# Halo gate product of a ConvFFN: a quarter of the inputs per 32 columns with 256 moving columns, in place of half the inputs with 128

### Which function is being tuned?

```python
D_MODEL, SEQ, D_FF, CONV_WIDTH = 1024, 512, 2816, 3

def conv_ffn(h, w_up, conv_w, conv_b, w_down):
    S_ = h.shape[1]
    gate, val = jnp.split(h @ w_up, 2, axis=-1)
    gp = jnp.pad(gate, ((0, 0), (CONV_WIDTH - 1, 0), (0, 0)))
    conv = conv_b
    for t in range(CONV_WIDTH):
        conv = conv + conv_w[t] * gp[:, t:t + S_]
    return (jax.nn.silu(conv) * val) @ w_down

def reference(x, ...):
    y = dilated_attention(x, attn_w_in, attn_w_out)
    x = layer_norm(ALPHA * x + y, ln_g[0, 0], ln_b[0, 0])
    f = conv_ffn(x, ffn_w_up[0], ffn_conv_w[0], ffn_conv_b[0], ffn_w_down[0])
    return layer_norm(ALPHA * x + f, ln_g[0, 1], ln_b[0, 1])
```

### What does the change do?

Each group of 32 columns now takes a quarter of the 1024 inputs and all 256 features of the chunk. A chunk's halo gate is thus 8 products of 256 moving columns instead of 16 of 128, and the four groups hold four partial sums of the same gates. The stored halo tile grows from 128 to 256 columns. `pick` loses its distinction between feature halves, so the sum over the groups becomes two products with ones and zeros, one for each 128 features, in place of one product for both.

```diff
-    pick = np.zeros((P, 2, CONV - 1))
+    pick = np.zeros((P, CONV - 1))
     for q in range(4):
         for t in range(CONV - 1):
-            pick[32 * q + HALO - CONV + 1 + t, q // 2, t] = 0.0 if core == 0 else 1.0
+            pick[32 * q + HALO - CONV + 1 + t, t] = 0.0 if core == 0 else 1.0
...
-            edge = ft("edge", [P, 2, P])
+            edge = ft("edge", [P, 2, CW])
...
                 w = cols(raw(FFN_AT["gate", c]))
-                for i in range(KT // 2):
+                for i in range(KT // 4):
                     for q in range(4):
-                        k, f = (q % 2) * (KT // 2) + i, q // 2
-                        last = mm(bank[32 * q:32 * q + 32, EDGE_BANK + c % 2, 0:P], x1h[:, k, :], w[:, k, f * P:(f + 1) * P],
-                                  start=i == 0, stop=i == KT // 2 - 1, skip_group_check=True)
+                        k = q * (KT // 4) + i
+                        last = mm(bank[32 * q:32 * q + 32, EDGE_BANK + c % 2, 0:CW], x1h[:, k, :], w[:, k, :],
+                                  start=i == 0, stop=i == KT // 4 - 1, skip_group_check=True)
                 last.then_inc(edge_done, 1)
...
                 pe.wait_ge(edge_stored, c + 1)
-                mm(b[:, :, 0:CONV - 1], edge[:, c % 2, :], pick[:, :].rearrange("p (f n) -> p f n", f=2),
-                   start=True, stop=True, skip_group_check=True).then_inc(up_turned, 1)
+                for f in range(2):
+                    last = mm(b[:, f, 0:CONV - 1], edge[:, c % 2, f * P:(f + 1) * P], pick[:, :],
+                              start=True, stop=True, skip_group_check=True)
+                last.then_inc(up_turned, 1)
...
             def store_edge(c):
                 sc.wait_ge(edge_done, c + 1)
-                act_(edge[:, c % 2, :], bank[:, EDGE_BANK + c % 2, 0:P], ACT.Copy).then_inc(edge_stored, 1)
+                act_(edge[:, c % 2, :], bank[:, EDGE_BANK + c % 2, 0:CW], ACT.Copy).then_inc(edge_stored, 1)
```

More of the change, by code:

```diff
@@ L175, in core_tables @@
             turn[32 * q + t, q // 2, t] = 1.0
-    parts = [np.vstack([c, c]), np.vstack([s, -s]), *masks, pick.reshape(P, 2 * (CONV - 1)), turn.reshape(P, 2 * HALO)]
+    parts = [np.vstack([c, c]), np.vstack([s, -s]), *masks, pick, turn.reshape(P, 2 * HALO)]
     return np.concatenate(parts, axis=1).astype(np.float32)
@@ L184 @@
 T_HALO = T_M0 + WIN
-T_TURN = T_HALO + 2 * (CONV - 1)
+T_TURN = T_HALO + CONV - 1
 T_ALL = T_TURN + 2 * HALO
@@ L207, in layer @@
         convp = sb("convp", [P, 4 * FT])
-        pick = sb("pick", [P, 2 * (CONV - 1)])
+        pick = sb("pick", [P, CONV - 1])
         stats = sb("stats", [P, 2, G, H])
```

### What did one profiled run look like?

How to read it: one execution, slowest core, us unless ns; L and a number is a source line. 1 busy time by engine, 2 the same in 40 slices (tenths; PEclk the granted TensorE clock), 3 DMA queues, 4 the chain that set the end, 5 groups by cost and what they waited for, 6 DMA issues and landing times.

```text
span 345.1 us, 7648 instructions; the slowest of 8 cores (343.3 to 345.1 us)
## 1 busy us (share of the span) xinstructions
PE 323.1 (94%) x3326; PEld 262.6 (76%) x3326; DVE 183.1 (53%) x370; ACT 100.9 (29%) x196; POOL 33.3 (10%) x44
## 2 busy tenths in 40 slices
PE   0899998999999999999999999999899999999991
PEld 0699997878888888888877898999766766666660
DVE  0034466728395475919887567889336231122134
ACT  1001344121123213121536467777301311111110
POOL 1011110213122121213020000000001000000001
PEclk9999999999999999999999999999999999999998
DMA  6999999992715245160649999999388999999951
GB/s 121 358 303 323 320 330 299 307 324 112 245 42 204 80 165 175 72 239 7 245 133 292 311 341 338 338 331 353 126 280 300 291 315 338 342 338 339 342 200 30
DMA packets 13096, 85.87 MB, mean 249 GB/s; under 512 B 1604, under 2 KB 2116, under 8 KB 3464
## 3 DMA queue, kind: packets, MB, share of 16 engines
q1 hardware_dynamic: 12904, 85.26, 74.2%
q10 hardware_dynamic: 160, 0.13, 0.1%
HBM read 85.12 MB, written 0.26 MB: 247 GB/s over the span
## 4 chain that ended last, share of the span: by engine, by line
PE 68%; issue 23%; DVE 3%; DMA 3%; ACT 1%; POOL 0%; SPq 0%; POOLq 0%; DVEq 0%; ACTq 0%
PE bank L435 9%; PE bank L437 8%; PE bank L436 8%; PE bank L484 7%; PE bank L463 7%; PE bank L594 4%; PE bank L468 4%; PE bank L601 4%; PE bank L603 3%; PE bank L602 3%; DMA raw_a<-in_w_qk 3%; PE bank L670 2%; PE bank L578 2%; PE bank L579 2%; PE bank L529 1%
## 5 line engine op out<-in xcount | busy, mean ns | idle before, releaser
L435 PE MATMUL bank<-xth,wh 128*128 128x512 f32 x128 | 51.6, 403 | 1.3 <-issue 1.3
L437 PE MATMUL bank<-xth,wl 128*128 128x512 f32 x128 | 49.9, 390 | 0.0
L436 PE MATMUL bank<-xtl,wh 128*128 128x512 f32 x128 | 49.9, 390 | 0.0
L601 PE MATMUL bank<-wh,yh 128*68 128x128 f32 x192 | 40.4, 243 | 2.3 <-DVE yl L1062 2.2
L1194 POOL TENSOR_TENSOR krot<-krot 128x512 f32<-128x512 f32 (+1 forms) x23 | 24.1, 1049 | 142.6 <-DVE krot L983 142.6
L603 PE MATMUL bank<-wh,yl 128*68 128x128 f32 x192 | 37.0, 225 | 0.0
L602 PE MATMUL bank<-wl,yh 128*68 128x128 f32 x192 | 37.0, 225 | 0.0
L463 PE MATMUL bank<-raw_a,xw 128*64 128x128 f32 x384 | 25.6, 288 | 10.1 <-DMA raw_a<-in_w_qk 10.1
L463 PEld LDWEIGHTS bank<-raw_a,xw 128*64 128x64 f32 x384 | 22.2, 144 | 13.9 <-issue 13.9
L1138 DVE TENSOR_SCALAR cv<-bank,convp 128x64 f32<-128x64 f32 x22 | 6.6, 340 | 48.3 <-PE bank L741 48.3
L1062 DVE TENSOR_TENSOR yl<-bank,yh 128x272 fp32r<-128x272 f32 (+1 forms) x32 | 25.3, 800 | 12.4 <-ACT yh L870 12.3
(11 more groups left out here) (127 smaller groups left out, 518.4 us busy)
## 6 DMA issues: line engine op xcount, KB each, us to landing
raw_a<-in_w_qk SPq DMA_DIRECT2D x23, 1024.0 KB, 8.7
raw_b<-in_w_up SPq DMA_DIRECT2D x13, 1024.0 KB, 21.8
raw_b<-in_w_v SPq DMA_DIRECT2D x8, 1024.0 KB, 13.5
raw_b<-in_w_down SPq DMA_DIRECT2D x5, 1024.0 KB, 24.7
raw_c<-in_w_up SPq DMA_DIRECT2D x5, 1024.0 KB, 31.3
raw_a<-in_w_v SPq DMA_DIRECT2D x4, 1024.0 KB, 7.4
raw_a<-in_w_up SPq DMA_DIRECT2D x4, 1024.0 KB, 17.6
raw_a<-in_w_out SPq DMA_DIRECT2D x3, 1024.0 KB, 26.0
```

What stands on the lines that cost most here:

```text
L435: mm(o, sh, mh, start=i == 0, stop=False)
L436: mm(o, sh, ml, start=False, stop=False)
L437: last = mm(o, sl, mh, start=False, stop=i == n - 1)
L601: mm(o, a, h, start=first, stop=False, skip_group_check=True)
```

### What were the times without the change?

| | before |
|---|---|
| time, median of 3 runs | 346.9 us (346.27 to 347.59) |
| the profiled execution | 346.96 us, span of its slowest core 345.1 us, cores 343.3 to 345.1 us |
| granted TensorE clock, mean by core | 0.994 to 0.996 |
| busy share of the span | PE 94%, PEld 76%, DVE 53%, ACT 29%, POOL 10% |
| HBM traffic | 85.12 MB read, 247 GB/s over the span |
| chain of waits, by engine | PE 68%, issue 23%, DVE 3%, DMA 3%, ACT 1% |

### What was expected?

TensorE was taken to bound the feed-forward loop, its costs counting in each of 11 chunks: 2.3 us for the second product less 1.3 us from the halo product gave +1.0 us, 347.9 us, range 346.5 to 349.3.

### Did it help?

New time over old: 1.0068, so slower.

The changed kernel took 349.31 us (median of 4 runs, 348.8 to 349.69), the kernel before 346.9 us (346.27 to 347.59 in 4 runs). The ratio is 1.0068 with a 95% interval of 1.0044 to 1.0092: slower by 2.4 us. The forecast was 347.9 us within 346.5 to 349.3, so the measured time lies at the upper end of the range. At 0.7% it fell among the times that are slower by over 0.5%, which had been given a chance of 0.20.

What follows compares the result with a forecast made beforehand.

Steps and rivals of the forecast that it cites:

- +1.0 us: Whole kernel: 2.3 us for the second product less 1.3 us from the halo product, giving 347.9 us, 0.3% above before.
- TensorE is the limit of the feed-forward loop: Feed-forward loop: TensorE's groups follow without a gap, so changes to its stream show in full, once per each of 11 chunks.
- The second product costs 0.21 us a chunk: Sum with ones and zeros: a product for the other 128 features costs another 0.21 us a chunk, 2.3 us in all.
- The wide halo product takes 0.89 us in place of 1.01 us: Halo product: 16 matmuls of 256 columns take 0.89 us, as in the output projection's halo rows, giving back 1.3 us.
- The 0.12 us: Halo product: the time given back per chunk, from 1.01 us to 0.89 us, 1.3 us in all.
- the rival explanation: Posed for an experiment: waits heading the down product cause the 0.11 us; moved, the halo group falls to 0.90 us.
- The halo product's time is nearly all streaming of columns: Halo product: same number of columns with half the weight loads; streaming stays, so only 0.12 us a chunk is given back.
- ScalarE's larger copy costs nothing: Halo tile copy: grows from 278 ns to about 384 ns, but the down and next own products stand before its reader.
- its slower case: Halo product keeps 1.01 us and each further product costs its full 0.28 us: 350.0 us; over 0.5% slower had 0.20.

Runs made afterwards that it cites:

- the first experiments: First runs of the kernel before with one part changed alone, such as the sum split in two: 371.09 us beside 371.09 us for the kernel before.

### Why was the prediction right in direction and too small?

The main cause of the slowdown is the second product with ones and zeros. The sum that turns the halo gates and adds their parts went from 0.21 to 0.43 us in each of 11 chunks, 0.22 us each, and next to nothing (0.01 us) was given back elsewhere. With that product split in two and the rest of the kernel left as it was, a chunk took 7.05 to 7.06 us against 6.83 us before and 7.04 us with the whole change. In 11 chunks that is 2.4 to 2.5 us, and the kernel was slower by 2.4 us (349.31 against 346.9 us) where +1.0 us had been forecast.

Point by point:

- **TensorE is the limit of the feed-forward loop, so its costs count once in each of the 11 chunks.** Right. The chunk's time rose by 0.21 us, 11 times that is 2.3 us, and the measured difference is 2.4 us.
- **The second product costs 0.21 us a chunk.** Right, measured at 0.22 us. The reason given, that it is a price for loading 128 by 128 weights twice, held for the second product. In the changed kernel each further matmul extended the group by 0.11 to 0.12 us, with 2 moving columns; with the weights cut to 64 columns by 0.06 us. By the Trainium skill, "TensorE: Matmul & The Clock Gate", section "LDWEIGHTS (loading the stationary operand)", a load's time goes by its columns at 1.2 per ns, an estimate of 107 ns for 128 and 53 ns for 64; the trace agrees, some 5 ns higher. A float32 product stands as two such pairs in the trace, so it pays the load twice. That the forecast's 0.21 us came so close was partly luck. It was read off the first product, where 0.18 of the 0.21 us lie between the start of its last matmul (309.43) and the halo group (309.61). That step holds a change of tile width. The second product adds none: it costs two steps of 0.11 us within the sum.
- **The wide halo product takes 0.89 us in place of 1.01 us and gives back 1.3 us in all.** This is the step that failed. It took 1.00 us, so the whole change gave back 0.1 us. With the wide product alone (still one product with ones and zeros, the halo gates of half the features left out), a chunk took 6.82 us against 6.83 us. The 0.89 us came from halo rows of the output projection, whose 16 matmuls were followed by more matmuls with tiles of the same width. In the loop the halo group, 32 columns wide, is followed by the down product, 64 wide. Where two halo groups stand back to back, the old form (32 matmuls of 128 columns) takes 0.89 us and the new form (16 of 256) 0.88 us. The 0.12 us was thus a price for what comes behind, which the change leaves in place, not a saving from fewer loads.
- **The extra 0.11 us is the change of tile width.** The forecast had no such term. With the halo product moved behind the down product, which adds one change of width, a chunk took 6.97 to 6.99 us, 0.14 to 0.16 us more: the down group rose from 1.78 to 1.88 us and the own product behind the halo group from 3.55 to 3.60 us. The down product's waits, the rival explanation, moved with it and left the halo group at 1.01 us. The loads show what differs: behind a group of the same tile width a group's first load starts 0.11 to 0.21 us before its first matmul, behind one of another width together with it (305.00 us for both, at the down product of the changed kernel). By the Trainium skill, "TensorEngine Tiling (Array Packing)", section "Key Properties", a change of the tiling mode drains TensorE; these traces agree that a change costs time and put 0.09 to 0.16 us on it. The drain itself is not shown whole: with ends that are modelled, the down group of the kernel before starts at 310.62 us, 0.07 us ahead of the end of the last halo round (310.40 + 0.29). The page would have warned that a row with the same width on both sides is no measure for one with a change.
- **The halo product's time is nearly all streaming of columns, which stays.** Right, and it should have been applied fully. One round of four column groups takes 0.11 us for 128 columns and 0.22 us for 256, so 8 rounds and 4 rounds cost the same. That halving the loads changed nothing says that they were hidden under the streaming in both forms.
- **ScalarE's larger copy costs nothing.** Right. It took 384 ns, 0.1 us more, and with it and the wide halo product a chunk still took 6.82 us.
- **The sum.** 2.3 less 1.3 gave +1.0 us; with both terms as measured it is 2.4 less 0.1, +2.3 us. The forecast named as its slower case that the halo product keeps 1.01 us and the product costs its full extent of 0.28 us, 350.0 us. The first half of that came true, the second did not: the start-to-start 0.22 us is the price, since the last matmul's tail overlaps what follows. The forecast thus named a reason for the slower outcome, but gave over 0.5% slower, which came, 0.20 and within 0.5% 0.71.

What stays open: no ratio of whole kernels stands behind the two halves alone. With the split sum the ratio to the kernel before was 1.0022 (0.9976 to 1.0067), with the wide halo product 1.0015 (0.9961 to 1.0069), both on a chip whose TensorE clock was below full. The attribution rests on chunks at full clock, which repeat within 0.01 us, but for one of the kernel before on one core: it took 7.24 us, and 0.2 us of that were a wait of TensorE's loads for a DMA of weights. The spans of cores with a mean clock of 0.993 or more point the same way, more roughly. On the chip of the first experiments they were 344.3 us on two cores for the kernel before, in the median 345.9 us (18 values) with the sum split, and 344.0 and 342.3 us with the wide halo product alone.

### What carries over to other kernels?

A duration borrowed from another place in the trace is good only if the group behind it is of the same kind: take it from start to next start, and look for a place where both forms stand ahead of the same neighbour. Here the old form's own back-to-back pair in the trace of the kernel before, at 0.89 us, would have shown that the new form saves nothing. Where column groups already run side by side and hide their loads, fewer and wider matmuls stream the same columns; a tiny product with 128 by 128 weights is not tiny, as here it cost two loads, 0.22 us.

### What did the runs show of the hardware that was not expected?

- A change of tile width costs TensorE about 0.1 us, and its weight loads no longer start ahead of the matmuls: 0.11 us behind the halo group, 0.14 to 0.16 us in all for one more change per chunk, and 0.09 us between the transposes and a sum narrowed to 64 columns. Narrowing the weights from 128 to 64 columns halved the step from matmul to matmul (0.11 to 0.06 us) and still left the chunk at 7.03 us against 7.04 us.
- Moving columns add to a full load and do not hide under it: a third product with 64 moving columns added 0.28 us a chunk, where one that moves 2 columns added 0.22 us. Why the 64 columns cost some 0.03 us in each of its two matmuls, and not the 0.05 us that the halo product's pace gives, was not looked into.
